# A hybrid attention layer: slots small and big by turns, the compressed chain across two branches, norms spread over the projections

## The chip, the cores and the metric

The kernel runs on the 8 cores of one Trainium2 chip, two dies of four cores. Each core has TensorE (PE in the profile; its weight loads are PEld), VectorE (DVE), ScalarE (ACT), GpSimd (POOL) and SyncE (SP), which issues DMAs. Each engine works off its own queue in order; engines wait for each other by semaphores. The metric is the time of the slowest core in microseconds of the device.

## The reference

One decoder layer: x (4, 4096, 1024), RMS norms, two attentions side by side, a gated merge and an MLP. Cut to what matters:

```python
h = rms_norm(x, g_attn); z = h @ w_in
# forgetting attention, 8 heads, causal
s = q @ k.T * SCALE + c[i] - c[j]          # c: cumulated log forget gates
o_fox = softmax(s, causal) @ v
# sparse attention, 8 heads in 2 key groups; query blocks of 128
kc, vc = compress_blocks(...)               # 255 blocks of 32 positions, stride 16
p_cmp = softmax(q @ kc.T * SCALE + bias);   o_cmp = p_cmp @ vc
imp = sum over a group's heads of p_cmp @ overlap      # per 64-position block
sel = top_k(imp with forced and valid blocks, 16)
o_slc = softmax over the 16 selected blocks
o_win = softmax over the last 512 positions, with bias
o_nsa = sum(sigmoid(gate) * [o_cmp, o_slc, o_win])
x = x + (sig(g_a) * (o_fox @ w_br_fox) + sig(g_b) * (o_nsa @ w_br_nsa)) @ w_out
x = x + relu(rms_norm(x) @ w_ff1)**2 @ w_ff2
```

A query block whose past has at most 16 blocks of 64 selects all of them, whatever `imp` is.

## The kernel before

Two cores share a batch element: one takes the even blocks of 128 queries, the other the odd ones, 16 each, called slots 0 to 15. Both compute all keys and values.

**Projections (to about 338 us).** The 4096 positions go in 8 groups of 512 (`stl`), each of 4 tiles of 128 (`tt`, tile j). A tile of x comes by DMA into one of two buffers (L562, asked for when the norm two tiles earlier is done), ScalarE norms it (`norm_act`, L940 to L946: a square with its sum, logarithm, exponential, scaled copy), TensorE transposes it (`tr_a`, L959), VectorE scales the transpose by the gain into `hTs` (`norm_dve`, L1322). TensorE then makes the values of the tile. After 4 tiles come 16 column blocks n of keys and queries for the whole group, with four PSUM banks by turns; ScalarE and VectorE evict them, blocks 4 and 5 by a two-step swap through one buffer (L819, L820 on ScalarE, L1352 on VectorE). The norm of tile j + 2 stands in every engine's list in the loop of tile j, so the first two norms of a group come at the end of the four tiles before, and none lies beside the column blocks. The store of a group's normed tiles (`h_own`, L700, GpSimd's queue) must have ended before its buffer is written again, two groups later.

**Attention (408 to 1275 us).** Slot g has three branches: forget (`fox`, 2g + 2 key tiles), window (`win`, up to 6) and selected (`slc`, 2g + 2). A key tile is a unit: TensorE makes scores of 128 keys by 8 heads of 128 queries into one of two PSUM pairs, ScalarE exponentiates all 1024 columns (L858), bias multiplies follow for the window and the newest selected tiles (L1418 and L1421 on VectorE, L747 on GpSimd), the forget branch's values are scaled (`vp`, L1409 and L738), and TensorE adds the unit to the output in PSUM banks 4 and 5, four units after its scores. At a branch's end (`fin`) VectorE copies bank 4 (L1427) and ScalarE bank 5 (L864) out, and VectorE divides and gates; GpSimd sums the branches (`sum`); `o_tr` and `o_out` transpose the slot's output.

Beside the units runs the compressed chain (`cmp_steps`): for each of two key groups scores (`c_qk`), exponentials (L875), sum, accumulation of the importance (L1461, L1464), transposes (`c_tr`, L1159) and their eviction (`c_eT`, L1498), output (`c_pv`, `c_on`); then importance, the 16 best (`c_imp`, `c_top`), and the mask, transposed by TensorE (`c_pn`, L1171) and copied into the other half of the query tile QA (`c_pno`, L1513, L1514), where the selected branch's score matmul reads it.

`slot_order` writes all of this as one list that every engine follows. Slots run 0 to 15; while slot g's units run, `next_steps` hands out first the end of slot g - 1 (`tail`) and then the whole chain of slot g + 1, at a pace of 66 steps over the slot's units; what is left is handed out at once at the slot's end (`drain`). `None` in `cmp_steps` ends a step. Bank 6 is shared by chain and tail.

**After attention (from 1275 us)** come the merge and the MLP, which the diff doesn't touch.

## Time and profile before

| | us |
|---|---|
| median of 3 runs | 1999.62 (1994.11 to 2002.34) |
| the profiled execution | 1997.36 |
| its span, slowest core (core 1) | 1995.8 |
| spans of all 8 cores | 1983.2 to 1995.8 |
| busy, whole span: TensorE / ScalarE / VectorE / GpSimd | 1663.2 / 993.5 / 881.9 / 466.5 |
| TensorE's clock, mean granted share | 0.904 |

All rows are of core 1. Times are counted from its first instruction. Busy time is the time in which an engine executes something; a matmul counts as busy while it is in flight. The granted clock is 1.00 at 2.4 GHz and 0.50 at 1.2 GHz. In a row of a stretch the busy time of each engine has its count of instructions behind it in brackets. A wait row names the waiting engine and line, and what came last before it went on; `arena` is the one SBUF tensor and `pair` one of the four PSUM tensors, so lines tell more than names. L950 is the helper of every matmul.

### The profile page before, as it was taken

How to read it: one execution, taken by the hardware profiler on the slowest of the kernel's cores; microseconds unless marked ns; L12 is line 12 of the kernel's file. 1: busy time of each engine (PE TensorE's matmuls, PEld its weight loads, DVE VectorE, ACT ScalarE, POOL GpSimd, SP SyncE). 2: the span in 40 equal slices, each digit the busy share in tenths (PEclk: the TensorE clock that was granted, in tenths of full speed). 3: DMA queues.
4: the chain of work that ended last, by engine and by line, in shares of the span. 5: the costliest groups of instructions: out<-in, count | busy, mean ns of one | idle time of the engine just before them, and what ended most of it. 6: DMA issues, size and time to landing. Idle time of an engine off the chain costs nothing.

```text
span 1995.8 us, 41430 instructions; the slowest of 8 cores (1983.2 to 1995.8 us)
## 1 busy us (share of the span) xinstructions
PE 1663.2 (83%) x14656; PEld 926.6 (46%) x14656; DVE 881.9 (44%) x1624; ACT 993.5 (50%) x1590; POOL 466.5 (23%) x456
## 2 busy tenths in 40 slices
PE   6788999846666677888878888799999999999897
PEld 3444555623343444555555545444444444444343
DVE  1333433356666676666655555123234042151322
ACT  3344453134455688889989889624223042140221
POOL 3000001123433445444445245022210000000000
PEclk9899999855577899889988989899999999999998
DMA  9932223963222212211222022521036447346252
GB/s 177 189 96 75 64 86 70 153 83 60 40 40 40 40 40 40 40 19 30 41 33 31 18 33 73 158 68 53 1 95 189 139 144 220 101 146 212 98 157 106
DMA packets 132395, 174.55 MB, mean 87 GB/s; under 512 B 42905, under 2 KB 99489, under 8 KB 131267
## 3 DMA queue, kind: packets, MB, share of 16 engines
q1 hardware_dynamic: 113300, 122.33, 21.0%
q0 software_dynamic: 18896, 49.56, 15.6%
q8 instruction: 125, 2.05, 0.4%
q14 instruction: 74, 0.61, 0.1%
HBM read 191.47 MB, written 46.70 MB: 119 GB/s over the span
## 4 chain that ended last, share of the span: by engine, by line
PE 57%; ACT 16%; DVE 10%; issue 10%; DMA 4%; SPq 1%; POOL 1%; DVEq 1%; ACTq 0%; POOLq 0%
PE pair L950 55%; ACT arena L858 11%; DMA arena<-xf 2%; ACT arena L875 1%; ACT arena L940 1%; DVE arena L1418 1%; DVE arena L1464 1%; DVE arena L1409 1%; ACT arena L946 1%; DMA out<-arena 1%; DVE arena L1498 1%; SPq L626 1%; DMA arena<-ohc 0%; POOL arena L764 0%; ACT arena L924 0%
## 5 line engine op out<-in xcount | busy, mean ns | idle before, releaser
L950 PE MATMUL pair<-arena 128*128 128x65 bf16 (+10 forms) x13936 | 1618.5, 279 | 238.3 <-DVE arena L1498 47.7
L950 PEld LDWEIGHTS pair<-arena 128*128 128x128 bf16 (+2 forms) x13936 | 878.9, 103 | 946.1 <-issue 413.4
L858 ACT ACTIVATE arena<-pair 128x1024 bf16<-128x1024 f32 x634 | 619.2, 1030 | 177.4 <-PE pair L950 173.0
L896 ACT ACTIVATE arena<-pair 128x512 f32<-128x512 f32 x128 | 76.0, 597 | 313.4 <-PE pair L950 310.4
L738 POOL TENSOR_TENSOR arena<-arena 128x520 bf16<-128x520 bf16 x136 | 163.8, 1213 | 287.8 <-PE pair L950 276.2
L1409 DVE TENSOR_TENSOR arena<-arena 128x520 bf16<-128x520 bf16 x136 | 132.3, 999 | 51.2 <-PE pair L950 51.2
L1568 DVE SCALAR_TENSOR_TENSOR arena<-pair,arena 128x512 bf16<-128x512 f32 x128 | 88.0, 690 | 120.1 <-ACT arena L896 120.1
L747 POOL TENSOR_TENSOR arena<-arena 128x512 bf16<-128x512 bf16 x90 | 112.5, 1273 | 21.7 <-ACT arena L858 21.3
L1538 DVE TENSOR_TENSOR arena<-pair,arena 128x512 f32<-128x512 f32 x32 | 20.6, 686 | 199.8 <-PE pair L950 199.8
L768 POOL TENSOR_SCALAR arena<-arena 128x1024 bf16<-128x1024 f32 x16 | 17.9, 1117 | 302.6 <-ACT arena L915 302.6
L1322 DVE TENSOR_TENSOR arena<-pair,arena 128x1024 bf16<-128x1024 bf16 x32 | 39.1, 1224 | 105.1 <-PE pair L959 97.2
L1551 DVE TENSOR_TENSOR arena<-pair,arena 128x512 f32<-128x512 f32 x32 | 22.1, 692 | 118.5 <-PE pair L950 118.5
L774 POOL TENSOR_TENSOR arena<-arena 128x512 bf16<-128x512 f32 x32 | 40.4, 1264 | 145.2 <-DVE arena L1554 145.2
L1418 DVE TENSOR_TENSOR arena<-arena 128x512 bf16<-128x512 bf16 x90 | 60.9, 697 | 16.0 <-ACT arena L858 15.8
L1421 DVE TENSOR_TENSOR arena<-arena 128x1024 bf16<-128x1024 bf16 x47 | 34.3, 738 | 70.7 <-ACT arena L858 70.7
L884 ACT ACTIVATE arena<-pair 128x512 f32<-128x512 f32 x32 | 19.1, 597 | 92.1 <-PE pair L950 92.0
L718 POOL DMA_DIRECT2D q_own<-arena x8 | 4.5, 559 | 245.6 <-ACT arena L831 245.6
L1464 DVE SCALAR_TENSOR_TENSOR arena<-arena 128x15 f32<-128x15 f32 (+15 forms) x96 | 53.4, 556 | 8.9 <-DVE arena L1461 0.2
L924 ACT ACTIVATE arena<-arena 128x1024 f32<-128x1024 f32 x16 | 16.8, 1052 | 81.0 <-DVE arena L1538 50.9
L1352 DVE SCALAR_TENSOR_TENSOR arena<-pair,arena 128x512 bf16<-128x512 f32 x16 | 39.9, 2495 | 38.2 <-ACT arena L820 38.2
L825 ACT ACTIVATE arena<-pair 128x512 bf16<-128x512 f32 x24 | 14.3, 597 | 64.4 <-PE pair L950 64.4
L940 ACT ACTIVATE arena<-arena 128x1024 bf16<-128x1024 f32 x32 | 33.7, 1053 | 23.3 <-DMA arena<-xf 14.6
(138 smaller groups left out, 955.9 us busy)
## 6 DMA issues: line engine op xcount, KB each, us to landing
arena<-wf_bf SPq DMA_DIRECT2D x256, 128.0 KB, 3.3
arena<-wf_bf SPq DMA_DIRECT2D x128, 256.0 KB, 4.2
arena<-xf SPq DMA_DIRECT2D x32, 512.0 KB, 4.5
wf_bf<-wf POOLq DMA_DIRECT2D x32, 512.0 KB, 12.0
arena<-xo SPq DMA_DIRECT2D x16, 512.0 KB, 5.1
out<-arena SPq DMA_DIRECT2D x16, 512.0 KB, 2.8
h_own<-arena POOLq DMA_DIRECT2D x8, 512.0 KB, 6.7
q_own<-arena POOLq DMA_DIRECT2D x8, 512.0 KB, 3.1
```

The lines of the kernel that those rows point to most:

```text
L738: e.tensor_tensor(VPs[j % 4], VF[:, j, :, :], wv, ALU.mult).then_inc(*e_vpP.up((g, j)))
L747: e.tensor_tensor(P3[:, 0:4, :], P3[:, 0:4, :], EBW[:, j - 2 * g + 4, 0:4, :], ALU.mult).then_inc(*e_pmP.up(u))
L774: e.tensor_tensor(MT[:, c, tsl], t1, t2, ALU.add).then_inc(*f_mt.up((stl, c)))
L858: e.activation(Pts[n % 5], scores(u)[:, :], AF.Exp, scale=SCALE).then_inc(*e_ex.up(u))
L896: e.activation(sqr[n % 2], bank(2 + ffc % 4)[:, 0:512], AF.Square).then_inc(*g_sq.up(n))
L940: e.activation(xns[b], xts[b], AF.Square, accum_out=sss[b]).then_inc(*a_step.up(("a0", j)))
L950: return e.matmul(o, lhsT, rhs, start=first, stop=last, skip_group_check=True)
L1352: v.scalar_tensor_tensor(dst, o.rearrange("p (b l) -> p b l", l=16), c01[:, 0:1], swp.rearrange("p (b l) -> p b l", l=16), ALU.mult, ALU.a ...
L1409: v.tensor_tensor(VPs[j % 4], VF[:, j, :, :], wv, ALU.mult).then_inc(*e_vpD.up((g, j)))
L1418: v.tensor_tensor(P3[:, 4:8, :], P3[:, 4:8, :], EBW[:, j - 2 * g + 4, 4:8, :], ALU.mult).then_inc(*e_pmD.up(u))
L1464: i_ = v.scalar_tensor_tensor(ac, sb[:, r, 0:ncol], cs, ac, ALU.mult, ALU.add)
L1568: v.scalar_tensor_tensor(ATt[:, ffc, :], bank(2 + ffc % 4)[:, 0:512], 0.0, sqr[n % 2], ALU.is_gt, ALU.mult).then_inc(*g_at.up(n))
```

## The change

1. Slots run in the order 7, 8, 6, 9, 5, 10, ... 0, 15. All "slot before" references go through `earlier`, double buffers through `buf`.
2. The chain of the next slot starts with the selected branch of the present one and goes on through the next one's forget and window branches; what is left then is drained. The pace is 42 or 56 steps over 88% of these units. Two steps more lie between exponential and sum, one more between `c_eT` and `c_pv`.
3. Slots 0 to 3 select every block, so their chains leave out accumulation, importance, ranking and mask; the mask half of QA is zeroed (memsets ahead of attention, and once more in slot 3's chain).
4. Bank 6 is handed on in an order kept by `slot_order` (`bank6`, `outputs`) and `read6`; a slot's output goes out when bank 6 is free. `ofb` has two buffers, `vma` one.
5. VectorE copies both output banks at a branch's end.
6. In the projections three of the four norms of the next group lie beside the column blocks, on all three engines; the last one lies in the group's first two tiles.
7. `c_pv` uses only the rows in use.

```diff
+ALL_SELECTED = 4
+SEQ = (7, 8, 6, 9, 5, 10, 4, 11, 3, 12, 2, 13, 1, 14, 0, 15)
...
+    def bank6(step):
+        while out6[0]:
+            yield None
+        in6[0] = True
+        yield step
...
     def cmp_steps(g):
+        ranked = g >= ALL_SELECTED
...
             yield ("c_exp", g, grp, 1)
             yield None
+            yield None
+            yield None
             yield ("c_sum", g, grp)
             yield None
-            yield ("c_acc", g, grp, 0)
...
+            if ranked:
+                yield ("c_acc", g, grp, 0)
+                yield None
+                yield ("c_acc", g, grp, 1)
+                yield None
+            yield None
+            yield from bank6(("c_tr", g, grp))
             yield None
             yield None
             yield ("c_eT", g, grp)
+            in6[0] = False
+            yield None
             yield None
             yield None
             yield None
...
+    def paced(g, n_units):
+        return cmp_steps(g), [CHAIN[g >= ALL_SELECTED] / (0.88 * n_units), 0.0]
...
+    for p, g in enumerate(SEQ):
         fox, win, slc = units_of(g)
...
+        yield from branch(g, "fox", fox, chain, pace)
+        if p < 15:
+            yield ("wg", SEQ[p + 1])
+        yield from branch(g, "win", win, chain, pace)
+        if p < 15:
+            yield ("wx", SEQ[p + 1])
+        for step in chain:
+            if step is not None:
+                yield step
+            else:
+                yield from ready(("o_out",))
+        if p < 15:
+            nf, nw, _ = units_of(SEQ[p + 1])
+            chain, pace = paced(SEQ[p + 1], len(slc) + len(nf) + len(nw))
+        yield from branch(g, "slc", slc, chain, pace)
+    yield from rest()
+CHAIN = (42, 56)
...
+        norm_act(e, 2)
         for stl in range(8):
             for tt in range(4):
                 j = stl * 4 + tt
-                if j + 2 < 32:
-                    norm_act(e, j + 2)
+                if tt == 0:
+                    norm_act(e, j + 3)
...
+                if stl < 7 and n in (1, 4, 7):
+                    norm_act(e, stl * 4 + 4 + n // 3)
...
-                e.activation(EV[:, 4:8, :], bank(5)[:, 0:260].rearrange("p (h d) -> p h d", h=4), AF.Copy).then_inc(*e_evA.up((g, ph)))
...
-                if j + 2 < 32:
+                if tt == 1:
                     tr_a(j + 2)
...
+                if stl < 7 and n in (4, 7, 11):
+                    tr_a(stl * 4 + 4 + (n - 3) // 4)
...
-                    if ti == 0:
+                    if ti == 0 and g >= ALL_SELECTED - 1:
                         e.wait_ge(*k_pno.at(g))
...
+                        nk = min(128, 16 * g + 15 - 128 * ch)
+                        i_ = mm(e, bank(7)[:, r * 64:r * 64 + 64], eT[0:nk, r, ch, :], VCA[0:nk, ch, grp, :], r == 0 and ch == 0, False)
...
+                if tt == 1:
+                    norm_dve(j + 2)
...
+                if stl < 7 and n in (4, 6, 10):
+                    norm_dve(stl * 4 + 4 + n // 5)
...
+        for b in range(2):
+            v.memset(QA[b][64:128, 0:4, :], 0.0)
+            v.memset(QA[b][0:64, 4:8, :], 0.0)
...
+                for n in range(2):
+                    v.tensor_copy(EV[:, n * 4:n * 4 + 4, :], bank(4 + n)[:, 0:260].rearrange("p (h d) -> p h d", h=4)).then_inc(*e_ev.up((g, ph, n)))
```

## Rows read from the trace of the kernel before

**Rows 1.** Stages: us; busy PE, PEld, DVE, ACT, POOL; clock, DMA share, GB/s.

```profile
58.00:110.00 52.00, 39.34 (x223) 21.76 (x222) 16.04 (x26) 17.67 (x35) 1.70 (x2) 0.83 0.83 177
110.00:306.00 196.00, 175.35 (x1210) 104.42 (x1208) 80.20 (x130) 89.77 (x180) 8.39 (x10) 0.99 0.26 82
306.00:338.00 32.00, 28.30 (x183) 16.25 (x184) 12.11 (x16) 11.45 (x24) 0.55 (x1) 0.95 0.09 34
408.00:1275.00 867.00, 646.41 (x9054) 410.67 (x9052) 522.83 (x1066) 661.62 (x952) 360.97 (x334) 0.83 0.26 44
```

**Rows 2.** Chain that ended last, shares by line: first 58:306 us, then 408:1275 us.

```profile
by line: PE pair L950 51.9%; DMA arena<-xf 14.8%; ACT arena L940 8.2%; issue 7.5%; ACT arena L946 5.5%; ACT arena L942 2.2%; DVE arena L1355 2.2%; PE pair L959 1.7%; DVE arena L1356 1.7%; ACT arena L800 1.6%; ACT arena L944 1.5%; ACT arena 
...
by line: PE pair L950 26.7%; ACT arena L858 24.6%; issue 19.3%; ACT arena L875 3.0%; DVE arena L1418 2.6%; DVE arena L1464 2.2%; DVE arena L1409 2.1%; DVE arena L1498 1.5%; POOL arena L764 1.1%; PE pair L1159 1.1%; ACT arena L864 1.0%; DVE 
```

**Rows 3.** Same view as group 1, attention cut at the first exponentials of slots 0, 4, 7, 9, 15.

```profile
408.00:568.00 160.00, 90.32 (x955) 52.81 (x953) 101.95 (x265) 70.35 (x154) 54.31 (x59) 0.57 0.38 59
568.00:713.00 145.00, 98.67 (x1306) 60.76 (x1304) 95.34 (x197) 96.19 (x150) 58.71 (x57) 0.79 0.23 39
713.00:810.60 97.60, 76.96 (x1166) 49.55 (x1161) 67.32 (x136) 83.54 (x121) 47.34 (x43) 0.93 0.24 40
810.60:1202.80 392.20, 320.64 (x4727) 209.06 (x4723) 229.05 (x429) 344.17 (x458) 173.04 (x153) 0.90 0.21 31
1202.80:1275.00 72.20, 59.82 (x921) 38.49 (x918) 29.16 (x41) 67.37 (x74) 27.56 (x22) 0.95 0.30 89
```

**Rows 4.** Busy time and count of the exponential (L858) alone, in two of these stretches.

```profile
408.00:568.00 160.00, 58.82 (x59) 0.57 0.38 59
...
810.60:1202.80 392.20, 326.43 (x338) 0.90 0.21 31
```

**Rows 5.** TensorE's waits, 408:713 us: us in total, times, longest.

```profile
PE pair L950 <- DVE arena L1498: 41.2, 16, 6.4
```

**Rows 6.** TensorE's waits, 713:1203 us.

```profile
PE pair L950 <- DVE arena L1418: 16.0, 15, 2.2
PE pair L950 <- ACT arena L864: 9.9, 16, 1.8
...
PE pair L950 <- DVE arena L1498: 6.6, 9, 1.5
```

**Rows 7.** Timeline, slot 0's chain, its first and last step: start us, us.

```profile
408.89 0.18 ACT L875 ACTIVATE arena<-pair 128x15 f32<-128x15 f32 x1
...
424.93 0.42 DVE L1514 COPY arena<-pair 64x512 bf16<-64x512 bf16 x1
```

**Rows 8.** Groups of instructions, 408:1275 us: busy us, mean ns | idle before, releasers.

```profile
L1464 DVE SCALAR_TENSOR_TENSOR arena<-arena 128x15 f32<-128x15 f32 (+15 forms) x96 | 53.4, 556 | 8.9 <-DVE arena L1461 0.2
...
L1427 DVE COPY arena<-pair 128x260 f32<-128x260 f32 x47 | 20.0, 425 | 33.4 <-PE pair L950 33.1 <-issue 0.3
...
L864 ACT ACTIVATE arena<-pair 128x260 f32<-128x260 f32 x47 | 18.7, 398 | 14.3 <-PE pair L950 14.3
```

**Rows 9.** Timeline, just before the first slot: start us, us, [idle before <- releaser].

```profile
404.49 0.91 DVE L1388 MEMSET arena<- 128x1024 bf16 x1 [0.26 <-issue]
...
406.32 0.59 PE L950 MATMUL pair<-arena 128*128 128x512 bf16 x1 [2.42 <-DVE arena L1389]
```

**Rows 10.** Timeline of the per-tile loop: a transpose of TensorE, two norms of ScalarE.

```profile
257.14 0.61 PE L959 MATMUL pair<-arena 128*128 128x128 bf16 x8 [0.92 <-ACT arena L946]
257.27 1.05 ACT L940 ACTIVATE arena<-arena 128x1024 bf16<-128x1024 f32 x1
...
260.97 1.06 ACT L940 ACTIVATE arena<-arena 128x1024 bf16<-128x1024 f32 x1
```

**Rows 11.** Waits, 58:306 us: us in total, times, longest.

```profile
PE pair L959 <- ACT arena L946: 17.8, 19, 4.9
...
PE pair L950 <- DVE arena L1352: 7.2, 6, 1.2
...
DVE arena L1322 <- DMA h_own<-arena: 7.6, 1, 7.6
```

More of the change, by code:

```diff
@@ L168, in cmp_steps @@
             yield None
-        yield ("c_imp", g)
-        yield None
-        yield ("c_top", g, 0)
-        yield None
-        yield ("c_top", g, 1)
-        for _ in range(5):
-            yield None
-        yield ("c_pn", g)
-        yield None
-        yield None
-        yield ("c_pno", g)
-    def tail(g):
-        while ("sum", g, "slc") not in ended:
+        if ranked:
+            yield ("c_imp", g)
+            yield None
+            yield ("c_top", g, 0)
             yield None
-        for _ in range(3):
+            yield ("c_top", g, 1)
+            for _ in range(5):
+                yield None
+            yield from bank6(("c_pn", g))
             yield None
-        yield ("o_tr", g)
-        yield None
-        yield None
-        yield ("o_out", g)
-        yield None
+            yield None
+            yield ("c_pno", g)
+            in6[0] = False
+        elif g == ALL_SELECTED - 1:
+            yield ("c_zero", g)
     def advance(gen, n):
@@ L197, in advance, with branch @@
                 yield step
-    def drain(gen):
-        for step in gen:
-            if step is not None:
-                yield step
-    def branch(g, ph, tiles, filler, pace):
+    def branch(g, ph, tiles, chain, pace):
         for ti, j in enumerate(tiles):
@@ L401, in _program @@
     coefc = AE.get([8], F32)
-    ofb = AE.get([8, 64], BF16)
+    ofb = [AE.get([8, 64], BF16) for _ in range(2)]
     onb = AE.get([8, 64], BF16)
@@ L416, in _program @@
     PN = AE.get([128], BF16)
-    vma = [AE.get([128], F32) for _ in range(2)]
+    vma = AE.get([128], F32)
     AF1 = Alloc(misc_end, R0)
@@ L573, in sp @@
         e.wait_ge(*st_q.at(6))
-        for g in range(2):
+        for g in SEQ[:2]:
             load_q(e, g)
@@ L974, in pe @@
         e.wait_ge(*ld_const.at("mb1"))
-        tr_a(0)
-        tr_a(1)
+        for j in range(3):
+            tr_a(j)
         e.wait_ge(*ld_wkvb.at(7))
```

237 lines of the change are left out of this document (119 added, 118 removed).

## The prediction

> **What bounds the kernel now.** I read the time by stage first. Three stretches matter here: the projections up to 338 us, the attention slots from 408 to 1275 us, and what comes after, which the diff doesn't touch [rows 1]. Then I followed the chain that ended last inside the first two. In the projections it runs over TensorE for 51.9%, but over the landing of x tiles for 14.8% and over the norm's two ScalarE passes (L940, L946) for 13.7% [rows 2]. In attention it runs over TensorE for 26.7%, ScalarE's exponential (L858) for 24.6%, and "issue" and small steps for the rest [rows 2]: no engine is full, the order of the queues is the limit.
>
> Attention is cut into 16 slots, so next I read the busy time by groups of slots [rows 3], each starting at its first exponential. Slots 0 to 3 have 58 units (score tiles), 4 to 6 have 90, 7 and 8 have 80, 9 to 14 have 336 and slot 15 has 70, 634 in all. ScalarE is the engine nearest to full: the exponential alone takes 326.43 us for 338 records in slots 9 to 14, 0.966 us each [rows 4]. So I count what ScalarE is idle. In slots 0 to 3 it is 160 - 70.35 = 89.7 us, 22.4 per slot; in 4 to 6 it is 48.8, 16.3 per slot; in 7 and 8 it is 14.1, 7.0 per slot; in 9 to 14 it is 48.0, 8.0 per slot; in slot 15, which has no compressed chain beside it, 4.8. Together 205.4 of 867 us, two thirds of it in the seven short slots. The granted clock tells the same: 0.57 of full in slots 0 to 3, 0.93 in 7 and 8 [rows 3].
>
> The cause is in the code. Every slot hides one compressed chain (that of the next slot) under its own units, and the chain is about as long for a slot of 12 units as for one of 66. In short slots its steps come at 66/26 = 2.5 to 66/34 = 1.9 per unit, so an engine reaches a step before its input is there, and everything queued behind it on that engine waits. TensorE's wait for the transposed probabilities (L1498) is 41.2 us in the first seven slots and 6.6 in the next eight [rows 5, 6].
>
> **Slots by turns.** The new order is 7, 8, 6, 9 ... 0, 15, and a chain runs from the selected branch of one slot to the window branch of the next. Counted from the code these windows have 40, 38, 40, 38, 40, 38, 40, 38, 40, 38, 40, 36, 40, 34 and 40 units, 580 in all, with 22 units (slot 7's forget and window branches) ahead and 32 (slot 15's selected branch) behind: 634 again. The pace is 56 steps over 88% of the window, 1.6 per unit, and a ranked chain now has 49 of them (43 before without the tail), the added ones between exponential and sum and between the eviction L1498 and its use. It ends after some 31 of 40 units, ahead of the wait for the mask (k_pno). These windows are nearest to old slots 7 and 8 (38 and 42 units, 1.74 and 1.57 steps per unit), so I take their 7.0 us of idle for each of the 15. The lower end is 4.8 (slot 15, no chain), the upper 16.3 (slots 4 to 6). That is 105 us. The 22 units ahead take some 22 x 0.966 = 21 us and carry a whole chain, the shortest of which ran from 408.89 to 425.35 us, 16 us [rows 7]; no row shows one over 22 units, so I bound it by 0 and 22.4 (slots 0 to 3) and take 10. The last 32 units get 3. Idle after: 105 + 10 + 3 = 118 us.
>
> The window branch, where VectorE and GpSimd multiply by the bias, mostly falls free of the chain now; I leave that as part of the lower end. Against it, slots 0 to 2 put three branch changes into 6 to 18 units; that is why I don't take less than 7.0 for the four windows without ranking.
>
> Moved past other queues: on SP a slot's query load still waits for the selected scores two places earlier in the order, so it leads the chain that needs it by the forget and window units of the slot between, 4 units only at slot 0. If it landed late there, TensorE would hold back all units queued behind the chain's first scores; once, a few us, within the bounds above. The mask constants (`vma`) now wait on SP for the ranking before; behind them stands only the next query load, which has to wait longer anyway. On TensorE the chain's uses of bank 6 now wait for the last reader of that bank; the list hands out no such step while an output is in the bank, so I count nothing.
>
> **No ranking in slots 0 to 3.** It removes the accumulations (L1461 and L1464; the latter 53.4 us for 96 [rows 8], so 13.4 us for four chains), the maxima, one transpose and the mask copy. All lie on VectorE, which is busy 522.8 of 867 us [rows 1]; they are hidden under other work, so I count nothing beyond the 7.0 above. If VectorE bounded those windows, it would be some 10 us more. The two clearing writes that replace them (at g = 3) lie in a chain and are covered the same way. The four new memsets of QA ahead of attention are not: TensorE sat idle 2.42 us for the last memset there, and one of 128x1024 took 0.91 us [rows 9]; four of half the size are 4 x 0.46 = +1.8 us (between 0 and 3.6).
>
> **VectorE copies both banks.** 47 copies of ScalarE in this stretch took 18.7 us, 398 ns each; VectorE's copy of the same shape takes 425 ns [rows 8]. ScalarE gets 18.7 us back. VectorE gets some 20 us more, beside other work, except where TensorE waits at a branch change: it waited 9.9 us for ScalarE's copy (16 times) and 16.0 us for the window multiplies behind the copies (15 times) in slots 7 to 14 [rows 6]. The first goes, the second may grow by 0.43 us a time; I count the two as equal. The Trainium skill, VectorE: DVE Perf Modes, Specifications, says that VectorE sits closer to SBUF and ScalarE closer to PSUM, which speaks against moving a PSUM copy this way. The trace agrees, by 27 ns a copy; by that rule alone the sum would be 1.3 us worse.
>
> **Denser units.** An exponential costs 58.82/59 = 0.997 us where ScalarE stalls between units, and 0.966 where it doesn't [rows 4]. For the 148 units of slots 0 to 6 that is -3.7 us.
>
> **Attention's sum.** ScalarE busy 661.6 - 18.7 - 3.7 = 639.2, idle 118, in all 757 against 867: -110 us.
>
> **Norms spread.** From 58 to 338 us TensorE is idle 12.7 + 20.6 + 3.7 = 37.0 us [rows 1]. In the per-tile loop ScalarE goes from one norm to the next in 3.70 us [rows 10], TensorE waits 19 times for the norm's last pass [rows 11], and the x tile after next is only asked for when a norm ends. The change moves three of four norms of a group of 512 positions into the 16 column blocks of the group before, where ScalarE waits for VectorE anyway (L1352), and TensorE, which waits 7.2 us for L1352 in six groups, does two of the moved transposes (0.61 us each) in that wait [rows 10, 11]. What moves with them: the loads of x, which are asked for earlier, on SP; nothing else is queued there then. VectorE's turn of the first tile of group 2 waits for the store of group 0 and waited 7.6 us for it [rows 11]; in its new place the evictions of group 1 are queued behind that wait, so the first stretch can't give all its 12.7 us. I leave 1.2 us idle per group plus this, some 11 us: -26 us, between -10 (only the direct waits for the norm, 17.8 us [rows 11], in part) and -37.
>
> **Sum.** -110 - 26 + 1.8 = -134 us. The profiled execution took 1997.4 us (span 1995.8), so 1863; the median of the runs is 2.3 us higher, so **1865**.
>
> **The rivals.**
> A. Chains cost nothing: 15 windows at 4.8, the first 22 units at 5, norms -36: 33 + 5 + 10 better, 1817. For it: the window branch falls free of the chain. Against: old slots 9 to 14, with 46 to 66 units per chain, still idle 8.0.
> B. Order helps only half: 11.7 us per window, midway between 7.0 and 16.3: 15 x 4.7 = 70 worse, 1935. If idle time is only moved and stays at 205, it is 1952. For it: the 48 branch changes stay, and VectorE is used as much per window as before.
> C. VectorE becomes what the branch changes wait for: the second copy lies on the path each time, 48 x 0.43 = 20 us, 1885. The wait for L1418 [rows 6] speaks for it; that the copies were already waited for by turns speaks against. It is also the way in which the skill's rule above would cost more than its 27 ns.
> D. Slower: each window idles as slots 4 to 6 did, 16.3 us, since TensorE meets L1498 too early; the first part costs 20. That is 15 x 9.3 + 10 = 150 worse, 2015. It decides from 134/15 + 7.0 = 15.9 us of idle per window. Against it: slots 7 and 8 with 1.74 and 1.57 steps per unit show 7.0, and only from 1.94 on is it 16.
> E. The change does not bite: idle time stays at 205 us, VectorE's copies cost what ScalarE's gave, the moved norms hold up as many evictions as they free tiles: 1865 + 87 + 19 + 26 = 1997.
>
> **How the numbers follow.** Forecast 1865: 0.50. A 0.14, B 0.18, C 0.12, D 0.04, E 0.02. The range takes in C, most of A and most of B: 1815 to 1940. Some 0.5% (10 us) is what a measurement can tell from no change. Faster: 0.94; within: 0.02; slower: 0.04.
>
> **What would show it.** ScalarE's idle time should be 6 to 9 us per window and evenly spread, TensorE's wait for L1498's successor under 15 us in all attention, the clock near 0.9 from the second window on. Attention should last some 757 us. In the projections the groups from 110 us on should start 36 us apart instead of 196/5 = 39 [rows 1], with no wait for ScalarE's second pass. The forecast is wrong if short slots keep over 12 us of idle each, or if TensorE waits in the column blocks for an x tile or a late eviction.

## The result and the profile after

The changed kernel takes **1948.5 us** (median), 0.9745 of the kernel before, 95% interval 0.9718 to 0.9772. The forecast was 1865 with a range of 1815 to 1940. The sign was right, the gain is 51 us instead of 134. Times of kernels here and below are medians of the runs in which neither die was slowed down; for one experiment (the copies back on ScalarE, order by turns) that is a single run.

All rows of the changed kernel are of core 5; its profiled execution took 1948.8 us, its span 1947.2. First the stages, in the columns of [rows 1]:

```profile
58.00:110.00 52.00, 40.58 (x268) 24.20 (x266) 17.07 (x28) 21.12 (x43) 1.73 (x2) 0.90 0.81 181
110.00:306.00 196.00, 192.00 (x1386) 119.81 (x1384) 92.35 (x151) 102.14 (x205) 12.27 (x15) 1.00 0.32 91
...
370.00:1226.00 856.00, 669.79 (x9044) 425.98 (x9044) 509.07 (x1019) 648.34 (x907) 353.34 (x335) 0.83 0.28 44
```

The projections gained more than forecast: TensorE is busy 192.00 of 196 us from 110 us on (175.35 before, [rows 1]), and attention starts at 370.3 us instead of 408.0. The groups are 34.5 us apart, as the once-a-group exponential of the gates shows, five groups from its first row here to its last (timeline: start us, us):

```profile
122.81 0.21 ACT L887 ACTIVATE arena<-pair 128x48 f32<-128x48 f32 x1
...
295.24 0.21 ACT L887 ACTIVATE arena<-pair 128x48 f32<-128x48 f32 x1
```

Attention is where the forecast failed: 856 us instead of 757, against 867 before. ScalarE is idle in it for 856.00 - 648.34 = 207.7 us; it was 205.4. What the forecast cut by 87 us did not shrink at all. Cut as the forecast cut it (first 22 units, fifteen windows in two halves, last 32 units):

```profile
370.30:403.70 33.40, 26.47 (x328) 16.77 (x327) 22.62 (x51) 24.01 (x41) 18.24 (x18) 0.60 0.73 87
403.70:801.70 398.00, 311.83 (x4244) 197.64 (x4244) 250.01 (x515) 304.33 (x435) 165.25 (x157) 0.87 0.27 35
801.70:1190.40 388.70, 302.99 (x4131) 194.18 (x4127) 228.23 (x441) 288.92 (x403) 165.10 (x156) 0.81 0.24 38
1190.40:1226.00 35.60, 28.20 (x346) 17.18 (x347) 8.21 (x14) 30.79 (x33) 4.45 (x4) 0.95 0.47 156
```

Idle are 9.4 us in the first part (forecast 10) and 4.8 in the last (forecast 3). The fifteen windows idle 786.70 - 593.25 = 193.5 us, **12.9 each where the forecast took 7.0**. And they are not alike. Here are six of the fifteen, in the same view: three that end in a small slot (6, 4, 0), then three that end in a big one (9, 11, 15):

```profile
457.30:506.70 49.40, 37.42 (x524) 23.12 (x524) 32.24 (x70) 38.54 (x56) 20.80 (x22) 0.90 0.31 41
...
667.10:715.20 48.10, 38.48 (x505) 23.59 (x505) 29.17 (x68) 38.49 (x56) 18.84 (x19) 0.89 0.33 42
...
1090.10:1129.00 38.90, 32.95 (x408) 19.58 (x405) 13.35 (x29) 34.24 (x54) 8.44 (x11) 0.96 0.25 51
```

```profile
506.70:560.30 53.60, 42.02 (x601) 27.32 (x600) 34.48 (x73) 40.72 (x58) 24.56 (x23) 0.87 0.26 37
...
715.20:773.20 58.00, 43.92 (x623) 28.67 (x621) 39.96 (x75) 41.29 (x58) 26.80 (x26) 0.85 0.27 33
...
1129.00:1190.40 61.40, 45.91 (x674) 31.60 (x673) 39.98 (x84) 41.53 (x58) 30.56 (x27) 0.72 0.06 15
```

Idle is the first number behind the bounds less the fourth busy time: 10.9, 9.6 and 4.7 us against 12.9, 16.7 and 19.9. Over all fifteen it is 9.5 us for a window into a small slot and 15.8 for one into a big slot. By the list, the end of the chain with its ranking then lies beside the big slot's forget branch, and so does a part of the rest that grows from half of the chain (slots 8 and 9) to nearly all of it (slot 15). Slot 14's forget branch (30 units) before and after, first the kernel before, then the changed one:

```profile
1128.20:1160.90 32.70, 27.31 (x519) 19.50 (x515) 24.23 (x32) 30.23 (x40) 19.16 (x18) 0.95 0.09 17
```

```profile
1036.50:1084.30 47.80, 34.56 (x539) 24.13 (x539) 33.11 (x64) 30.63 (x39) 21.65 (x22) 0.71 0.09 18
```

15 us more for the same units, with 9 us more of VectorE's work in it, and TensorE's granted clock down from 0.95 to 0.71: more of the branch runs at 1.2 GHz. The same sum, slot by slot, from the starts of the 634 exponentials, in us:

| | slots 0-3 | slots 4-6 | slots 7-15 | of these forget / window / selected | attention |
|---|---|---|---|---|---|
| before | 160.0 | 145.0 | 560.9 | 248.7 / 71.4 / 240.8 | 865.9 |
| changed | 88.1 | 124.5 | 641.8 | 332.3 / 55.1 / 254.4 | 854.4 |
| natural order, new window | 128.0 | 137.3 | 583.7 | 260.4 / 53.0 / 270.3 | 849.1 |
| natural order, old window behind the output | 139.3 | 141.2 | 559.2 | 242.8 / 80.6 / 235.8 | 839.7 |
| no ranking | 82.1 | 114.6 | 580.8 | 271.5 / 51.8 / 257.5 | 777.5 |
| no scaling of values | 88.3 | 117.7 | 593.2 | 283.8 / 55.9 / 253.5 | 799.2 |
| slower pace | 89.3 | 121.4 | 631.7 | 298.4 / 83.6 / 249.6 | 842.4 |

The short slots gave 92 us; slots 7 to 15 took 81 of them back, nearly all in the forget branch. There TensorE is idle 80.6 us instead of 40.1 and busy 251.7 us instead of 208.6 for the same units, so half of the price is idle time and half is work that runs at the lower clock.

The same starts say where in the branch the price lies. In slots 8 to 15 the first ten units take 136.8 us instead of 79.2, the last eight 93.9 instead of 74.9, and those between 77.2 instead of 73.8. In the old list the chain beside a big slot began at the slot's eleventh unit or later, behind the output of the slot before. In the changed one it is under way from the branch's first units on, while the slot before is still being copied out.

TensorE's waits in attention (us in total, times, longest) say what it stands for:

```profile
PE pair L1002 <- ACT arena L914: 49.1, 185, 0.8
PE pair L1002 <- DVE arena L1485: 32.8, 31, 5.7
PE pair L1223 <- DVE arena L1546: 21.4, 9, 5.1
PE pair L1002 <- DVE arena L1475: 17.7, 18, 2.5
PE pair L1002 <- DVE arena L1478: 11.2, 9, 3.2
PE pair L1230 <- DVE arena L1555: 6.6, 2, 4.0
...
PE pair L1002 <- DVE arena L1555: 5.4, 6, 1.5
```

L1555 is the old L1498, 47.8 us before [rows 5, 6] and 12.0 now: that wait went as forecast. Largest now are the exponential (L914; 43.6 before), VectorE's copies at a branch's end (L1485), the end of the ranking (L1546, for which the mask's transpose L1223 waits) and the bias multiplies (L1475, L1478). None of these waits is new. The kernel before had, in all attention:

```profile
PE pair L1171 <- DVE arena L1489: 31.4, 9, 5.3
PE pair L950 <- DVE arena L1418: 18.2, 16, 2.2
PE pair L950 <- DVE arena L1427: 17.4, 35, 4.1
...
PE pair L950 <- ACT arena L864: 11.0, 19, 1.8
```

L1489 is the old end of the ranking, L1427 and L864 are the old copies. What moved is the place: of the 31.4 us for the ranking only 0.8 lay in slots 7 to 15, of the 21.4 now 14.9 lie in their forget branches, and of the waits for the copies 15.9 instead of 4.6. The timeline of slot 15's chain shows how (VectorE's list from the importance on, then TensorE; start us, us, [idle before]):

```profile
1173.38 1.02 DVE L1466 TENSOR_TENSOR arena<-arena 128x520 bf16<-128x520 bf16 x1 [0.57 <-PE pair L1002]
...
1174.32 0.67 DVE L1526 TENSOR_REDUCE arena<-arena 128x128 f32<-128x512 f32 x1
...
1178.84 0.25 DVE L1546 TENSOR_SCALAR arena<-arena 128x64 bf16<-128x64 f32 x1
1179.01 1.31 DVE L1466 TENSOR_TENSOR arena<-arena 128x520 bf16<-128x520 bf16 x2
...
1172.85 1.30 PE L1002 MATMUL pair<-arena 128*128 128x65 bf16 x24
...
1179.24 0.26 PE L1223 MATMUL pair<-arena 128*128 128x128 bf16 x1 [1.78 <-DVE arena L1546]
...
1179.47 7.11 PE L1002 MATMUL pair<-arena 128*128 128x65 bf16 x74
```

For 4.8 us VectorE does nothing but rank, two scalings (L1466) queue up behind it, and TensorE, which got to the mask's transpose too early, stands 1.78 us. The 74 matmuls behind it take 0.096 us each, where 24 of the same shape took 0.054 us each at 1172.85; the granted clock is 0.60 from 1179.5 to 1186.6 and 1.00 in the stretch before the wait.

### The profile page after: what moved, and what is told of

Same layout as the page of the kernel before. It is cut to its first block, busy times and chain, and to the rows that moved or that the text cites. A ratio compares the mean times of both kernels' runs of the same rounds, so it can differ in the third digit from the quotient of the medians.

```text
span 1947.2 us, 41080 instructions; the slowest of 8 cores (1929.2 to 1947.2 us)
## 1 busy us (share of the span) xinstructions
PE 1671.8 (86%) x14652; PEld 940.0 (48%) x14652; DVE 869.7 (45%) x1582; ACT 978.4 (50%) x1542; POOL 458.7 (24%) x456
## 4 chain that ended last, share of the span: by engine, by line
PE 63%; ACT 11%; DVE 11%; issue 9%; DMA 3%; SPq 1%; DVEq 1%; ACTq 0%; POOL 0%; POOLq 0%
PE pair L1002 61%; ACT arena L914 9%; ACT arena L927 1%; DVE arena L1475 1%; DVE arena L1466 1%; DMA arena<-xf 1%; DMA out<-arena 1%; DVE arena L1521 1%; DVE arena L1485 1%; PE pair L1011 1%; DVE arena L1518 1%; DMA arena<-ohc 1%; SPq L679 1%; DVE arena L1526 0%; DVE arena L1478 0%
## 5 line engine op out<-in xcount | busy, mean ns | idle before, releaser
L1002 PE MATMUL pair<-arena 128*128 128x65 bf16 (+11 forms) x13936 | 1632.1, 281 | 193.0 <-ACT arena L914 49.1
L1002 PEld LDWEIGHTS pair<-arena 128*128 128x128 bf16 (+3 forms) x13936 | 891.3, 104 | 906.6 <-issue 369.4
L914 ACT ACTIVATE arena<-pair 128x1024 bf16<-128x1024 f32 x634 | 619.6, 1032 | 206.3 <-PE pair L1002 199.8
L791 POOL TENSOR_TENSOR arena<-arena 128x520 bf16<-128x520 bf16 x136 | 153.3, 1131 | 224.0 <-PE pair L1002 177.9
L1466 DVE TENSOR_TENSOR arena<-arena 128x520 bf16<-128x520 bf16 x136 | 106.1, 785 | 61.0 <-PE pair L1002 59.1
L1475 DVE TENSOR_TENSOR arena<-arena 128x512 bf16<-128x512 bf16 x90 | 74.7, 870 | 32.3 <-ACT arena L914 32.2
L807 POOL CAST arena<-arena 128x508 bf16<-128x508 f32 (+15 forms) x32 | 21.0, 656 | 175.8 <-ACT arena L927 175.8
L1485 DVE COPY arena<-pair 128x260 f32<-128x260 f32 x96 | 36.5, 422 | 56.8 <-PE pair L1002 56.8
L1404 DVE SCALAR_TENSOR_TENSOR arena<-pair,arena 128x512 bf16<-128x512 f32 x16 | 40.0, 2502 | 31.5 <-ACT arena L874 30.7
L1478 DVE TENSOR_TENSOR arena<-arena 128x1024 bf16<-128x1024 bf16 x47 | 33.3, 721 | 45.8 <-ACT arena L914 45.8
## 6 DMA issues: line engine op xcount, KB each, us to landing
arena<-wf_bf SPq DMA_DIRECT2D x256, 128.0 KB, 3.1
```

The source lines that it names most:

```text
L791: e.tensor_tensor(VPs[j % 4], VF[:, j, :, :], wv, ALU.mult).then_inc(*e_vpP.up((g, j)))
L914: e.activation(Pts[n % 5], scores(u)[:, :], AF.Exp, scale=SCALE).then_inc(*e_ex.up(u))
L1002: return e.matmul(o, lhsT, rhs, start=first, stop=last, skip_group_check=True)
L1404: v.scalar_tensor_tensor(dst, o.rearrange("p (b l) -> p b l", l=16), c01[:, 0:1], swp.rearrange("p (b l) -> p b l", l=16), ALU.mult, ALU.a ...
L1466: v.tensor_tensor(VPs[j % 4], VF[:, j, :, :], wv, ALU.mult).then_inc(*e_vpD.up((g, j)))
L1475: v.tensor_tensor(P3[:, 4:8, :], P3[:, 4:8, :], EBW[:, j - 2 * g + 4, 4:8, :], ALU.mult).then_inc(*e_pmD.up(u))
```

## The experiments

Theory: **VectorE's list.** Beside the forget branch VectorE has the scaling of the values, and in the new window also a big slot's accumulations and ranking at 1.6 steps per unit; its copies and masks come late, TensorE stands and falls to half clock. Rivals: idle time is only moved, whatever the steps' places (B's second half); the second copy (C).

### One part at a time

**Norms at their old places.** The old lists of the projections in all three engines, the core being:

```diff
-        norm_act(e, 2)
-                if tt == 0:
-                    norm_act(e, j + 3)
+                if j + 2 < 32:
+                    norm_act(e, j + 2)
-                if stl < 7 and n in (1, 4, 7):
-                    norm_act(e, stl * 4 + 4 + n // 3)
```

> Edit: the norms of the projections at their old places; all of attention stays changed. If the 37.7 us by which attention starts earlier are all from the norms and nothing of them is given back in attention: 1980 to 1992. If part of it is only a stretch that moves (a transfer or a store that attention waits for anyway): 1955 to 1975. The forecast had 26 us: 1974.

1983.9 us, 0.9928 (0.9907 to 0.9949). The norms are worth 35 us; attention starts 36.6 us later here (406.9), so little of them is given back.

**Natural order.**

```diff
-SEQ = (7, 8, 6, 9, 5, 10, 4, 11, 3, 12, 2, 13, 1, 14, 0, 15)
+SEQ = tuple(range(16))
```

> Edit: the slots in their natural order 0 to 15, with every other part of the change kept (chain from a selected branch to the next window branch, no ranking in slots 0 to 3, VectorE's copies, norms spread). The forecast's idea (idle time of short windows is what the order saves, 16 to 22 us a window against 7): 50 to 90 us slower than the changed kernel, 2000 to 2040. Rival 'idle is only moved' (a chain costs much the same in every window): within 15 us of the changed kernel, 1935 to 1965. Theory 'VectorE's list' lies between: the long chains get windows of 44 to 68 units instead of 34 to 40 and grow cheaper, the short ones get 10 to 24 and grow dearer: 1935 to 1985.

1947.3 us, 0.9754 (0.9731 to 0.9778): the same as the changed kernel. With the chain in its new window the order by turns is worth nothing; the table shows the short slots losing 53 us and the long ones gaining 58. The time fits rival and theory alike and doesn't decide between them. What tells more is slot 14's forget branch. The accumulations and the ranking of a chain stand beside it here too, but at 0.94 steps per unit instead of 1.6, and it takes 31.5 us instead of 47.8:

```profile
1075.90:1107.40 31.50, 26.40 (x508) 18.80 (x504) 23.59 (x49) 28.46 (x32) 19.99 (x18) 0.95 0.16 29
```

**Copies of bank 5 back on ScalarE.**

```diff
+            elif kind == "fin":
...
+                e.activation(EV[:, 4:8, :], bank(5)[:, 0:260].rearrange("p (h d) -> p h d", h=4), AF.Copy).then_inc(*e_evA.up((g, ph)))
...
-                for n in range(2):
-                    v.tensor_copy(EV[:, n * 4:n * 4 + 4, :], bank(4 + n)[:, 0:260].rearrange("p (h d) -> p h d", h=4)).then_inc(*e_ev.up((g, ph, n)))
+                v.tensor_copy(EV[:, 0:4, :], bank(4)[:, 0:260].rearrange("p (h d) -> p h d", h=4)).then_inc(*e_ev.up((g, ph)))
```

> Edit: at a branch's end ScalarE copies bank 5 out again, as before the change; all else stays changed. Rival 'second copy' (the copy that went to VectorE stands behind its other work and TensorE waits 32.8 us for both copies): that wait falls to 15 us or less and the time to 1920 to 1935. Theory 'VectorE's list': the wait for VectorE's first copy stays, since what stands ahead of it on VectorE (bias multiplies, accumulations) stays, and ScalarE gets 18.7 us more work; 1942 to 1965.

1952.5 us, too near to the changed kernel for a single run to tell apart. TensorE still stood 35.0 us for VectorE's one copy, and 14.0 us for ScalarE's. The second copy isn't the cause; rival C falls.

**Ranking in slots 0 to 3 too.**

```diff
-ALL_SELECTED = 4
+ALL_SELECTED = 0
```

> Edit: the limit for 'all selected' is 0 instead of 4, so slots 0 to 3 rank as the others do; all else stays changed. The forecast counted the ranking of these four slots at nothing, as work hidden on VectorE: 1940 to 1955. Theory 'a chain's price is its steps' (ranking took 75 us for twelve chains in the run without any ranking, 6.2 us each): 4 x 6.2 = 25 us slower than the changed kernel, 1965 to 1985.

1943.8 us, 0.9737 (0.9721 to 0.9752): no dearer than without. The forecast's zero held, and my theory's price per ranking did not: a ranking has no fixed price, it depends on what stands beside it.

### What crowds the forget branch

**No ranking at all.** All blocks are read in the selected branches, so the output is another.

```diff
-ALL_SELECTED = 4
+ALL_SELECTED = 16
```

> Edit: no slot ranks (the limit for 'all selected' is 16 instead of 4): accumulation, importance, ranking and mask are left out of the twelve chains that have them, so the selected branch of these slots reads every block and the output is another. VectorE loses 55.5 us of accumulations (L1518, L1521) and 64 us of importance, ranking and mask copies, TensorE twelve transposes. Theory 'VectorE's list': these steps are what delays VectorE's copies and multiplies and TensorE's next unit: 60 to 100 us less in attention, 1850 to 1890, forget branches of slots 8 to 15 near 1.25 us per unit instead of 1.46 to 1.7. Rival 'the chain's rest' (exponentials, transposes and their evictions hold TensorE up, ranking is hidden): at most 30 us less, 1918 to 1948.

1871.5 us, 0.9376 (0.9350 to 0.9402), 77 us less. Slots 7 to 15 fall from 641.8 to 580.8 us, nearly all of it in the forget branches. Slot 14's, 47.8 us long with ranking:

```profile
979.80:1018.40 38.60, 32.42 (x536) 23.59 (x534) 23.09 (x39) 30.50 (x40) 23.76 (x22) 0.73 0.11 19
```

Accumulation and ranking of the twelve ranked chains cost 77 us at most: the edit lowers the pace too, as an unranked chain goes by the first number of `CHAIN`, 42 instead of 56 steps over 88% of the window. Those of four more, for slots 0 to 3, cost nothing: they fall beside a big slot's selected branch and a few units of a small slot.

**No scaling of the values.** `vp` left out of the list; the forget branch's output is another.

```diff
-            if ph == "fox":
-                later(1, ("vp", g, j))
...
-                    V = VPs[j % 4][:, h, :] if ph == "fox" else (VW if ph == "win" else VS)[:, j, h // 4, :]
+                    V = VF[:, j, h, :] if ph == "fox" else (VW if ph == "win" else VS)[:, j, h // 4, :]
```

> Edit: the changed kernel, but the forget branch's values are not scaled (vp is left out on VectorE and GpSimd, TensorE reads the unscaled values), so the output is another. VectorE loses 106 us of work, GpSimd 153 us, nearly all of it beside the forget branches. Theory 'ranking and vp share VectorE there': the forget branches of slots 8 to 15 fall from 1.46 to 1.7 us per unit to 1.3 or less, 30 to 60 us less, 1890 to 1920. Rival 'the chain's own long steps' (TensorE waits only 3.8 us for vp itself; what it waits for are copies, accumulations and the ranking, which stay): at most 15 us less, 1933 to 1950.

1889.3 us, 0.9463 (0.9443 to 0.9484), 59 us less, with every ranking in place. In the changed kernel TensorE waited only 3.8 us for the scaling (L1466) itself, so most of its price came by another way. What is queued behind it on VectorE is the likely one: the wait for the copies (L1477 here) is 14.4 us instead of 32.8, that for the window multiplies (L1467) 13.7 instead of 17.7.

```profile
PE pair L996 <- DVE arena L1477: 14.4, 25, 3.0
PE pair L996 <- DVE arena L1467: 13.7, 13, 2.5
```

With either half of the load gone, the forget branches of slots 7 to 15 fall from 332.3 to 271.5 and 283.8 us, but not to the 248.7 of before: each half carries a part, and neither is all of it. The scaling was never taken out of the old list. An estimate bounds what it could cost there: 216 exponentials at 1.032 us need 223 us, so at most 26 us of the old 248.7 could have gone, against 48.5 here. How much of it is VectorE's time and how much GpSimd's (which does half of the scaling) isn't told apart.

**Eleven empty steps ahead of the mask's transpose.**

```diff
-            for _ in range(5):
+            for _ in range(11):
                 yield None
             yield from bank6(("c_pn", g))
```

> Edit: eleven empty steps instead of five between the ranking (c_top) and the transpose of the mask (c_pn). Theory 'VectorE's list': the compressed chain now ends inside the forget branch, TensorE reaches the mask's transpose before VectorE has worked off its list, stands (21.4 us in 9 waits for L1546) and then runs the next two to three units at half clock, 1.9 us each instead of 0.95. It expects the wait for the mask below 4 us, the last three units of a ranked slot's forget branch near 1.0 us, 25 to 50 us less in attention: 1900 to 1925. Rival 'idle is only moved' (each window has a fixed price, whatever its steps' places): the wait comes back at other steps of the chain, 1940 to 1955. Rival 'second copy': no change, 1945 to 1952.

1924.1 us, 0.9638 (0.9622 to 0.9655), 24 us less, just inside the theory's band. The last eight units of the forget branches of slots 8 to 15 take 72.2 us instead of 93.9, while their first ten stay dear (139.0). The direct wait (21.4 us) is nearly gone, if not below the 4 us expected:

```profile
PE pair L1223 <- DVE arena L1546: 4.8, 1, 4.8
```

**Copies ahead of the chain's step**, and the eleven steps. In each unit the branch's steps are handed out before the chain's.

```diff
+            yield from ready(("pv", "fin", "sum", "o_out"))
             pace[1] += pace[0]
             yield from advance(chain, int(pace[1]))
             pace[1] -= int(pace[1])
-            yield from ready(("pv", "fin", "sum", "o_out"))
```

> Edit: eleven empty steps ahead of the mask's transpose, and in every unit the branch's own steps (output matmuls, copies at a branch's end) stand ahead of the chain's step instead of behind it, on all engines. To be set against the kernel with the eleven steps alone (1924). Theory 'VectorE's list' (TensorE waits 32.8 us for the copies L1485, since they stand behind the chain's accumulations): that wait halves, 10 to 25 us less, 1900 to 1915. Rival 'idle is only moved': the chain's steps come as much later, 1918 to 1930.

1931.5 us, 0.9684 (0.9657 to 0.9711): 7 us slower than the eleven steps alone, L1485 still 29.9 us. Theory wrong here: it isn't the one step just ahead that makes the copies late.

**Importance in two steps**, and the eleven steps.

```diff
-            yield ("c_imp", g)
+            yield ("c_imp", g, 0)
+            yield None
+            yield ("c_imp", g, 1)
```

> Edit: eleven empty steps ahead of the mask's transpose, and the importance (c_imp, four dependent instructions of VectorE, some 2.4 us in one piece) handed out as two steps of two. To be set against the kernel with the eleven steps alone (1924). If it is the length of the piece that holds up VectorE's copies: 5 to 15 us less, 1909 to 1919. If it is the amount of VectorE's work, whatever its pieces: 1920 to 1930.

1923.6 us, 0.9634 (0.9619 to 0.9649): no difference: not the length of the piece is what counts.

**Slower pace.**

```diff
-CHAIN = (42, 56)
+CHAIN = (42, 49)
```

> Edit: the changed kernel with the ranked chains at 49 instead of 56 steps over 88% of the window: 1.39 instead of 1.59 steps per unit, so that a chain ends at unit 35 of 40 instead of 31. If the density of the steps is what the forget branches suffer from: 10 to 25 us less, 1924 to 1938. If it is the amount of VectorE's work that stands beside them, at whatever pace: 1942 to 1954.

1930.3 us, 0.9665 (0.9642 to 0.9688), 18 us less. The forget branches of slots 7 to 15 fall by 34 us, and the window branches, into which the chain's end now falls, rise by 28. Slot 14's forget branch:

```profile
1031.50:1071.30 39.80, 31.64 (x542) 23.09 (x541) 28.04 (x56) 30.15 (x40) 22.16 (x21) 0.79 0.04 9
```

So density matters; my "at whatever pace" was wrong.

### The window

**Natural order and the old window**: the next slot's chain beside all three branches of the present one, begun at once.

```diff
-            chain, pace = paced(SEQ[p + 1], len(slc) + len(nf) + len(nw))
+            chain, pace = paced(SEQ[p + 1], len(fox) + len(win) + len(slc))
...
+        yield from drain(chain)
```

> Edit: natural order, and the chain of the next slot again beside all three branches of the present one, as before the change; no ranking in slots 0 to 3, VectorE's copies, the norms and bank 6's order stay changed. To be set against the kernel in natural order with the chain in its new window (1945 to 1950). Theory 'new window costs' (slots 7 to 15 took 583 us there and 561 us before the change): 15 to 25 us faster, 1920 to 1935. Rival 'a chain costs the same in either window': 1940 to 1955.

2034.2 us, 1.0189 (1.0169 to 1.0209). Neither theory: the query load isn't there when the chain begins at once.

```profile
PE pair L1009 <- DMA arena<-q_own: 45.4, 14, 4.2
```

With the eleven steps as well:

> Edit: as the kernel with the natural order and the chain's old window, and eleven empty steps instead of five between ranking and the transpose of the mask. If the two effects add: 20 to 28 us below that kernel. If the wait for the mask is a matter of pace (at 1.0 step per unit five steps are five units, at 1.6 they are three), only slots 4 to 8 gain: 5 to 15 us below it.

2017.8 us, 1.0103 (1.0084 to 1.0122), 16 us less, between the two bands, and still 47.0 us for the load. As the load is so late, this pair doesn't tell what the window is worth.

**Old window, begun behind the output** of the slot before, as the old list did it.

```diff
+    def behind(h, g):
+        while ("sum", h, "slc") not in ended:
+            yield None
+        for _ in range(6):
+            yield None
+        yield from cmp_steps(g)
...
+            chain, pace = behind(SEQ[p - 1], SEQ[p + 1]), [66.0 / (len(fox) + len(win) + len(slc)), 0.0]
```

> Edit: natural order, chain of the next slot beside all three branches of the present one, but it begins only behind the output of the slot before, at 66 steps per slot, as before the change; the rest stays changed. The kernel whose chain began at once took 2034 us; TensorE waited 45.4 us there for the query load. If that load and the half clock behind it were all that was dear: 1935 to 1960, as in the new window (1946). If the old window is dear in itself (the ranking of a chain then stands beside the selected branch, the first half of it beside the forget and window branches): 1970 to 2000.

1928.9 us, 0.9662 (0.9641 to 0.9683): **19 us faster than the change, without its order and its window.** Both bands expected more. Slots 7 to 15 take 559.2 us as before the change (560.9), where the new window in the same order took 583.7. So a chain has no fixed price, and that rival falls. The first ten units of the forget branches of slots 8 to 15 are back at 76.2 us (108.0 in the new window), slot 14's forget branch is back, clock and all:

```profile
1067.50:1100.30 32.80, 27.95 (x521) 20.19 (x518) 22.63 (x33) 30.09 (x40) 19.22 (x18) 0.90 0.05 13
```

**On top of it**, in turn: eleven empty steps (at 72 steps per slot), ranking in slots 0 to 3 too, copies of bank 5 on ScalarE (as above).

```diff
-            for _ in range(5):
+            for _ in range(11):
...
-            chain, pace = behind(SEQ[p - 1], SEQ[p + 1]), [66.0 / (len(fox) + len(win) + len(slc)), 0.0]
+            chain, pace = behind(SEQ[p - 1], SEQ[p + 1]), [72.0 / (len(fox) + len(win) + len(slc)), 0.0]
```

```diff
-ALL_SELECTED = 4
+ALL_SELECTED = 0
...
+                at[0] += 1
                 yield from ready(("o_out",))
```

> Edit: natural order, chain in its old window behind the slot's output, and eleven empty steps ahead of the mask's transpose (72 steps per slot instead of 66 to make room). To be set against the same kernel with five (1929), where TensorE stands 14.4 us in 5 waits for the mask. Theory 'the wait for the mask is a cost of its own': 8 to 18 us less, 1911 to 1921. Rival 'the denser pace gives it back': 1924 to 1936.

> Edit: natural order, chain in its old window, and slots 0 to 3 rank as the others do. To be set against 1929. In the order by turns this ranking cost nothing, since it stood beside long selected branches. Theory 'two cures for one trouble' (leaving the ranking out and mixing long slots among short ones both relieve the short slots, so that their gains don't add): 20 to 40 us slower, 1949 to 1969. Rival 'ranking of short chains is free anywhere': 1925 to 1937.

> Edit: natural order, chain in its old window, and ScalarE copies bank 5 out at a branch's end, as before the change. To be set against 1929. In the order by turns this made 0 to 5 us. If VectorE's copies are a gain that was hidden there by the crowd beside the forget branch: 10 to 20 us slower, 1939 to 1949. If they are neutral: 1924 to 1936.

1931.4, 1937.9 and 1941.1 us (0.9670, 0.9699, 0.9729, each within 0.0025). With eleven steps TensorE still stood 10.4 us for the mask (14.4), so that run fits the rival but doesn't tell what the wait costs. Ranking everywhere took 9 us more, far nearer to the rival than to "two cures for one trouble". But that kernel also counts a unit for every empty step that is handed out at a slot's end (`at[0]`), and by it the chains of slots 3, 5, 7, 9 and 11 begin earlier. Slots 0 to 3 took 155.7 us instead of 139.3, so ranking isn't free there; slots 4 to 15 took 16.3 us less. VectorE's copies are worth 12 us.

### Both cures

**Pace and mask**, first this, then `(42, 47)` with seven empty steps:

```diff
-            for _ in range(5):
+            for _ in range(9):
...
-CHAIN = (42, 56)
+CHAIN = (42, 52)
```

> Edit: the changed kernel with ranked chains at 52 instead of 56 steps over 88% of the window (1.48 per unit) and nine empty steps instead of five ahead of the mask's transpose; a chain ends at unit 36 of 40. If pace and mask are two troubles, the gains (24 us with eleven empty steps, 19 us with 49 steps) add in good part: 1905 to 1918. If both cure the same stall: 1919 to 1931.

> Edit: the changed kernel with ranked chains at 47 steps (1.34 per unit) and seven empty steps ahead of the mask's transpose; a chain ends at unit 38 of 40, in the window branch. If density is the trouble, as the run with 49 steps says: 1908 to 1922. If the ranking then crowds VectorE in the window branch, which multiplies by the bias there (5.7 us before, 9.7 with 49 steps): 1923 to 1936.

1921.4 us, 0.9611 (0.9591 to 0.9632), and 1955.5 us, 0.9789 (0.9768 to 0.9809). Whether the two cures add is not decided by the first. It has four of the seven steps by which the slower pace cut (18 us) and four of the six empty steps (24 us); in proportion that is 10 + 16 = 26 us, and 27 were measured. At 1.34 steps per unit the chain ends too late, and neither band held: TensorE now stands for the mask's copy itself.

```profile
PE pair L1002 <- DVE arena L1571: 36.8, 11, 4.3
```

The first of the two is the fastest complete kernel found, 27 us under the change and 77 under the kernel before; it can't be told apart from the eleven steps alone.

## Why the forecast missed

**The step that failed is "so I take their 7.0 us of idle for each of the 15".** It measured 12.9, which makes 15 x 5.9 = 88 of the 98.8 us missing in attention. I had matched windows by units and steps per unit (old slots 7 and 8: 1.74 and 1.57) and read their idle time from one row for the whole slot [rows 3]. What I left out is beside what each step lies. In the old list the chain of slots 7 and 8 began at the eleventh unit of the forget branch, behind the output of the slot before; its first half stood beside the rest of that branch and the window branch, and the ranking beside the selected branch, where VectorE has little to do. In the new window of a big slot the ranking and half to nearly all of the chain stand beside the forget branch, from its first units on.

The branch alone doesn't make the price: at 0.94 steps per unit the ranking beside slot 14's forget branch cost nothing. Nor does the pace alone: old slots 7 and 8 had 1.74 and 1.57 steps per unit. Both together cost 84 us in the forget branches of slots 7 to 15. The natural order, which has the lower pace and no short slot ahead of a big one, brought slots 7 to 15 from 641.8 to 583.7 us, and the old window in that order to 559.2. Of the 57.6 us in the first ten units of slots 8 to 15, leaving out the ranking (at a lower pace) took back 20, leaving out the scaling 25, the slower pace 11, the natural order 29 and the natural order with the old window all. The 19.0 us in the last eight go with the mask's transpose: eleven empty steps took back all of them.

Point by point:
- "Slots by turns" as a cure of the short slots: right as far as it went, slots 0 to 6 lost 92 us (53 of them by the order itself, set against the natural one) and L1498's wait fell from 47.8 to 12.0 us. Its price in the long slots, which the forecast held at nothing, was 81 us. In rival B's words, idle time was moved: 207.7 us against 205.4. That its 1952 us lies within 4 of the result is in part luck, as the norms brought 10 us more and ScalarE's work 9 us less than it assumes.
- First 22 units (10 us, a guess between two bounds), last 32 (3 us): measured 9.4 and 4.8.
- No ranking in slots 0 to 3 at nothing: right in this order. In the natural one with the old window ranking cost 16 us in these slots, if the other difference of that kernel is left aside.
- "VectorE copies both banks", -18.7 us of ScalarE's time, and "denser units", -3.7: ScalarE's busy time fell by 13.3, not 22.4. That is the other 9 us. The exponentials are busy 619.6 us for 619.2 and gained nothing: the 0.997 and 0.966 us were busy time divided by count, and neighbours overlap. A copy overlaps its neighbours too: where ScalarE got 48 of them back in the natural order (19.4 us), its busy time rose by 13.2. The Trainium skill, VectorE: DVE Perf Modes, Specifications, places ScalarE nearer to PSUM, which spoke against this move; the copy itself took 422 ns against 398 [rows 8], as that has it, but with the copy on ScalarE the kernel was 12 us slower in the natural order, and not faster in the order by turns.
- C, the second copy as the new bound: TensorE's wait for the copies did become its longest one on VectorE (32.8 us, before 17.4 and 11.0 on two engines), but with one copy on each engine it stayed at 35.0. C named the right place and the wrong cause.
- Norms: forecast -26, measured -35 to -38, at the end of its range; groups 34.5 us apart, not 36. From 110 us on TensorE is idle 4 us of 196; I had left it 1.2 per group and the wait for the store.
- "Evenly spread": 4.7 to 20.8 us per window.
- The clock "near 0.9 from the second window on": 0.87 and 0.81 in the two halves, 0.72 to 0.77 in the last windows into big slots.

Not settled: what makes the first units of a forget branch cost what they do at 1.6 steps per unit, engine by engine. Shown is that it goes with the place and the pace of the chain there, and that ranking and scaling each carry a part. Whether VectorE's time, GpSimd's or the memory they share sets the price was not tried, nor was a chain in the order by turns that begins behind the output of the slot before.

## What to carry over

Idle time of a mixed schedule is priced by branch, and by the place in the branch, not by slot: before moving a filler, list for each of its steps which engine it needs and what that engine does beside it in the new place. A filler (here the chain) that is hidden at one step per unit may stall its host at 1.6. When a change has several parts, the short and the long cases should be summed apart, as a gain in the one is easily paid by the other.

## What I had not expected of the chip

**VectorE may be slowed by GpSimd.** The scaling of 128x520 took VectorE 0.68 to 0.70 us in all 76 cases in which GpSimd was idle. In the other 60 half took no longer, but some took up to 1.55 us beside GpSimd's scaling (L791) and up to 1.78 beside its sum (L817). From slot 14's forget branch:

```profile
1048.54 1.05 POOL L791 TENSOR_TENSOR arena<-arena 128x520 bf16<-128x520 bf16 x1 [6.84 <-DVE arena L1500]
1049.02 1.13 DVE L1466 TENSOR_TENSOR arena<-arena 128x520 bf16<-128x520 bf16 x1
...
1049.55 1.72 POOL L817 TENSOR_TENSOR arena<-arena 128x512 bf16<-128x512 f32 x1
1050.38 1.46 DVE L1466 TENSOR_TENSOR arena<-arena 128x520 bf16<-128x520 bf16 x1 [0.23 <-PE pair L1002]
```

With the scaling gone on both engines, the accumulation (L1521) took 405 ns in the mean instead of 507. The Trainium skill, GPSIMD Engine Reference, Specifications, says that GpSimd shares its SBUF interfaces with VectorE, with contention where a VectorE instruction has two SBUF inputs; the trace agrees for some of the scalings, with 1.46 us against 0.69.

**One VectorE instruction may hang for 5 to 8 us behind GpSimd's DMA issues.** The window multiply takes 0.43 us in the median; one, right behind three large issues of GpSimd, took over 7 (here with the one before it, 7.69 for two), and TensorE stood 5.74 us:

```profile
809.69 1.51 POOL L782 DMA_DIRECT2D wf_bf<-wf  x3
...
810.73 7.69 DVE L1475 TENSOR_TENSOR arena<-arena 128x512 bf16<-128x512 bf16 x2
```

The kernel before has two such (accumulations of 5.89 and 4.79 us), each behind the same three issues, the natural order two window multiplies of 8.07 and 6.10. Behind most of the other issues there is none. That the issues cause it was not tried.
